# A hybrid decoder layer on eight cores: the first four FFN tiles accumulated together, a contraction tile at a time

## The chip, the cores and the metric

The kernel is one program on the 8 cores of one Trainium2 chip. Each core computes its own 64 tokens of the output; for that it computes the first FFN and the keys and values for all 512 tokens itself, on weights that every core reads. The metric is the device time of the slowest core in microseconds. The median before is 611.71 us.

## The reference, cut to what matters

The layer is FFN, token mixer, FFN, and a last norm. The change touches only the first part:

```
mod = silu(c) @ w_ada + b_ada                     # 9 vectors of 1024: shift, scale, gate for 3 stages
u   = rms_norm(x) * g_ffn1 * (1 + sc1) + sh1      # 512 tokens x 1024
h   = x + 0.5 * gt1 * ((silu(u @ w1_gate) * (u @ w1_up)) @ w1_down)     # hidden width 2816
...                                               # norm, mixer (NSA + sliding window), FFN 2, last norm
```

## The kernel before

Everything of the first FFN is kept transposed: 128 features on the partitions, 512 tokens along the free dimension. `hT` holds x as 8 tiles (contraction tiles, `DT` = 8). The hidden width is 22 FFN tiles of 128, taken as 11 groups of two (`g`, `s`). For precision each weight and each activation is split in two parts of a narrower format, `hi` (a copy on ACT, `split_hi`) and `lo` (the rest, raw - hi, `split_lo`), and each product is three matmuls (`split_terms`): hi hi, lo hi, hi lo. One `gate_up` of an FFN tile is thus 2 parts x 8 contraction tiles x 3 = 48 matmuls of 128 x 512; `down(g)` is 8 output tiles x 2 x 3 = 48, in banks 4 to 7 by turns, and `add_down(g, m)` on DVE adds each output tile to `hT` and frees its bank.

The modulation vectors come from `ada(i)`: one DVE product of a 128 x 1024 tile of w_ada with silu(c) spread over the partitions, with a sum along the row. There are 72 of them, in the order `ADA_ORDER`: shift and scale of stage 1 in turns (16), its gate (8), then the rest, 6 a group. `mod1(t)` makes the shift and the gain column for contraction tile t.

The order of work on each engine is written out by hand; engines wait on semaphores. The opening:

- SP issues vec, x in four pieces of two tiles, c broadcast to 128 partitions, then weights: gu(0,0), ada, gu(0,1), ada and so on. A load waits until its buffer is free, and all loads behind it on SP wait with it.
- ACT squares the 8 tiles of x (L266), DVE adds six of them up (L275), PE sums over the partitions with a column of ones (L289). DVE computes rstd in twelve small steps (`vector_rsqrt`, L318 to L332), PE spreads it over the partitions (L299), ACT copies it out (L662).
- For each tile t: DVE makes ada 2t, 2t + 1 (L831) and mod1 (L838, L841); GpSimd makes xn = hT * rms (L340); ACT makes u_hi and u (L353, L357) from xn, gain and shift; GpSimd makes u_lo (L346). GpSimd also splits the first weight tile (L368).
- PE takes, per contraction tile, 12 matmuls for group 0 and, two tiles behind, 6 for the first tile of group 1 (L1134); then gate_up(1,1), then down(0).

For group g from 2 on, PE does gate_up(g,0), gate_up(g,1), down(g-1). On DVE `hidden` (L858), `hidden_lo` (L864), the weight splits (L368), six ada and eight `add_down` (L869) stand in a fixed order. On ACT stand the silu (L655), `hid_hi` (L659) and the hi parts (L364).

Of the kernel before, what the change touches and what calls it, by code (L numbers as in the profile page):

```python
# [21 lines left out]
F32 = mybir.dt.float32  # L22
# [45 lines left out]
ADA_FIRST = 16  # L68
ADA_EXTRA = 8
ADA_PER_GROUP = 6  # L70
K_TILES = ["kc", "vc", "ks", "kw", "kb"]
# [58 lines left out]
def allocate(nc, ctx):  # L130
# [48 lines left out]
    k.gu_early = [parts(f"gu_early{s}", [P, 2, DT, P], kb, kb + 8) for s, kb in enumerate((150, 182))]  # L179
    k.dn = parts("dn", [P, 2, D], 90, 98)  # L180
    k.dn_last = parts("dn_last", [P, 2, D], 58, 66)
# [8 lines left out]
    k.ada_extra = [at(f"ada_extra{j}", [P, D], F32, kb) for j, kb in enumerate((166, 170, 174, 178, 118, 122, 126, 198))]  # L190
# [11 lines left out]
    k.norm1 = norm_buffers(k, 1, sq=90, total=98, xn=(106, 108, 110), u32=(112, 114, 116), ss=(4,), bc=(5,))  # L202
# [168 lines left out]
def build(nc, a):  # L371
    with ExitStack() as ctx:
# [3 lines left out]
        n1, n2 = k.norm1, k.norm2  # L376
# [5 lines left out]
        s_ada_raw = [S(f"ada_in{j}") for j in range(ADA_RING + ADA_EXTRA)]  # L382
        s_ada_used, s_rms1 = S("ada_used"), S("rms1_copied")
        s_mod1, s_mod = S("mod1_ready"), S("mod_ready")
# [4 lines left out]
        s_raw_dn = pair("dn_in")  # L389
# [53 lines left out]

        early = ADA_FIRST + 4
        ada_of_group = [[early], list(range(early + 1, 3 * DT))]
        ada_of_group += [list(range(i, i + ADA_PER_GROUP)) for i in range(3 * DT, len(ADA_ORDER), ADA_PER_GROUP)]
        ada_of_group += [[] for _ in range(GROUPS - len(ada_of_group))]

        def ada_buffer(i):

            first = ADA_RING + ADA_EXTRA
            j = i if i < first else (i - first) % ADA_RING
            return j, 1 + (i - first) // ADA_RING if i >= first else 0

        def ada_weights(i):
            j, _ = ada_buffer(i)
            return k.ada[:, j] if j < ADA_RING else k.ada_extra[j - ADA_RING][:, :]

        def gu_parts(g, s):

            return [x[:, :] for x in k.gu_early[s]] if g == 1 else [x[:, s] for x in k.gu]

        def gu_bank(g, s, part):

            return bank[6 + part if (g, s) == (1, 0) else part * 2 + s]
# [28 lines left out]
        with nc.Block() as block:  # L494
            @block.sync
            def _(sp):
                def load_ada(i):
                    j, before = ada_buffer(i)
                    if before:
                        last = max(x for x in range(i) if ada_buffer(x)[0] == j)  # L500
                        sp.wait_ge(s_ada_used, last + 1)
                    sp.dma_start(ada_weights(i), a.w_ada[ADA_ORDER[i]]).then_inc(s_ada_raw[j], 16)

                def load_gu(g, s):
                    if g == 1:
                        sp.wait_ge(s_gu_lo[s], 1)
                    elif g == 2:
                        sp.wait_ge(s_up[s], 1)
                        sp.wait_ge(s_gu_lo[s], 2)
                    elif g >= 1:  # L510
                        sp.wait_ge(s_up[s], g)
                    sp.dma_start(gu_parts(g, s)[0], a.gu1[g * 2 + s]).then_inc(s_raw_gu[s], 16)

                def load_dn(g):
                    last = g == GLAST
                    if last:
                        sp.wait_ge(s_up[0], GROUPS)
                        sp.wait_ge(s_dn_hi, 2 * g)
                    elif g >= 1:
                        sp.wait_ge(s_dn_mm, DT * g)  # L520
                    for s in range(2):
                        sp.dma_start((k.dn_last if last else k.dn)[0][:, s], a.dn1[g * 2 + s])\
                            .then_inc(s_raw_dn[s], 16)
                sp.dma_start(k.vec[:, :], a.vec).then_inc(s_vec, 16)
                xT = a.xT.rearrange("(t p) n -> p t n", p=P)
                for part in range(DT // X_TILES):
                    tiles = slice(part * X_TILES, (part + 1) * X_TILES)
                    sp.dma_start(k.hT[:, tiles], xT[:, tiles]).then_inc(s_x[part], 16)
                sp.dma_start(k.cbc[:, :], a.c.to_broadcast([P, D])).then_inc(s_c, 16)
# [4 lines left out]
                for i in range(2, ADA_FIRST):  # L534
                    if i == 6:
                        load_gu(1, 0)
                    load_ada(i)
                load_gu(1, 1)
                for i in range(ADA_FIRST, 3 * DT):
                    if i == ADA_FIRST + 4:  # L540
                        load_dn(0)
                    load_ada(i)
                load_gu(2, 0)
                for g in range(GROUPS):
                    pieces = [i + ADA_RING for i in ada_of_group[g] if 3 * DT <= i + ADA_RING < len(ADA_ORDER)]
                    for i in pieces[:3]:
                        load_ada(i)
                    if 2 <= g < GLAST:
# [7 lines left out]
                    if 1 <= g < GLAST:  # L556
# [8 lines left out]
                    if g >= 1:  # L565
                        load_dn(g)
# [28 lines left out]
            def _(pool):  # L595
                G = nc.gpsimd
                G.memset(k.ones[:, :], 1.0).then_inc(s_ones, 1)
                pool.wait_ge(s_gu_hi[0], 1)
                raw, hi, lo = gu_parts(0, 0)
# [28 lines left out]
            def _(act):  # L628
                A = nc.scalar
                act.dma_start(k.idF[:, :], a.ident).then_inc(s_idf, 16)  # L630
                for t in range(DT):
                    if t % X_TILES == 0:
                        act.wait_ge(s_x[t // X_TILES], 16)
                    norm_scalar_square(k, n1, act, t)
                act.wait_ge(s_c, 16)
                A.activation(k.cbc[:, :], k.cbc[:, :], ACT.Silu).then_inc(s_csil, 1)

                def gu_hi(g, s):
                    act.wait_ge(s_raw_gu[s], (g + 1) * 16)
# [3 lines left out]
                def dn_hi(g):  # L643
                    raw, hi, _ = k.dn_last if g == GLAST else k.dn
                    if g == GLAST:
                        act.wait_ge(s_up[1], GROUPS)
                    for s in range(2):
                        act.wait_ge(s_raw_dn[s], (g + 1) * 16)
# [11 lines left out]
                gu_hi(0, 0)  # L660
                act.wait_ge(n1.s_bc, 1)
                A.activation(k.rms1[:, :], n1.bc[0][:, :], ACT.Copy).then_inc(s_rms1, 1)  # L662
                gu_hi(0, 1)
                for t in range(DT):
                    act.wait_ge(s_mod1, 2 * t + 2)
                    norm_scalar_modulate(k, n1, act, k.gain[:, 0], k.mod[:, 0:DT], t)
                    if t == 2:
                        gu_hi(1, 0)
                gu_hi(1, 1)
                A.activation(k.warm[:, :], k.ones[:, :], ACT.Silu)  # L670
                for g in range(GROUPS):
                    silu(g, 0)
                    if g >= 2:
                        dn_hi(g - 1)
# [877 lines left out]
```

## Time and profile before

| what | value |
|---|---|
| time, median of 3 runs | 611.71 us (608.78 to 617.11) |
| span of the profiled execution (core 0, slowest) | 607.2 us |
| spans of the eight cores | 603.2 to 607.2 us |
| PE busy | 547.2 us (90%) |
| DVE busy | 341.8 us (56%) |
| ACT busy | 185.3 us (31%) |
| GpSimd busy | 49.8 us (8%) |

The profile gives the span of the execution it recorded, from the first to the last instruction; the time of that very execution is not recorded apart from it, and the median of the runs lies 4.5 us above the span. Times within the profile are microseconds from the start of the span. "Idle before" names who released an instruction that had waited. Matmuls overlap, so the pitch from start to start is their cost and not the duration of one.

### The profile page before, as it was taken

The page shows a single profiled execution, that of the slowest core. Times are in us where ns is not written, and L with a number is a line of the kernel's source. Part 1 is how long each engine was busy: PE and PEld are TensorE (multiplying, and loading weights), DVE is VectorE, ACT ScalarE, POOL GpSimd, SP SyncE. Part 2 cuts the span into 40 slices and gives each one's busy share as a digit, 9 for nine tenths or more (in the row PEclk, how much of TensorE's full clock was granted, in tenths as well). Part 3 has the DMA queues.
Part 4 walks back from the last instruction along what each step waited for, and adds up shares of the span by engine and source line. Part 5 has one row for each costly group of instructions (what it writes and reads, how often), then busy time and mean ns, then how long its engine had stood idle before and what let it go on. Part 6 is the DMA issues. An engine that isn't in the chain of part 4 may idle for free.

```text
span 607.2 us, 6768 instructions; the slowest of 8 cores (603.2 to 607.2 us)
## 1 busy us (share of the span) xinstructions
PE 547.2 (90%) x2740; PEld 405.4 (67%) x2740; DVE 341.8 (56%) x557; ACT 185.3 (31%) x281; POOL 49.8 (8%) x40
## 2 busy tenths in 40 slices
PE   0367999999999999999999999999999998799764
PEld 0346888888888888888888888899696542333122
DVE  2699987666667675867667666586605611300002
ACT  4433342313123222222221342357216760111001
POOL 0465400000000000000000000332100000000000
PEclk9989999999999999999999999999999999799998
DMA  7993886666778776646464432333599999999990
GB/s 238 331 326 116 236 278 183 218 230 184 240 242 263 234 225 249 235 150 223 157 234 144 139 111 97 138 141 139 172 321 338 341 336 336 336 335 341 339 334 21
DMA packets 28510, 140.41 MB, mean 231 GB/s; under 512 B 4288, under 2 KB 4672, under 8 KB 17984
## 3 DMA queue, kind: packets, MB, share of 16 engines
q1 hardware_dynamic: 28336, 139.92, 69.3%
q8 instruction: 21, 0.34, 0.3%
q14 instruction: 9, 0.07, 0.0%
q10 hardware_dynamic: 144, 0.07, 0.0%
HBM read 139.72 MB, written 0.26 MB: 231 GB/s over the span
## 4 chain that ended last, share of the span: by engine, by line
PE 74%; DMA 11%; DVE 10%; ACT 3%; issue 1%; POOL 0%; SPq 0%; DVEq 0%; ACTq 0%
PE bank L1134 37%; PE bank L1152 17%; DMA stream_slot<-in_stream 9%; PE bank L1249 8%; PE bank L1214 4%; PE bank L1242 2%; DMA hT<-in_xT 2%; DVE ada_extra L831 1%; PE bank L1170 1%; DVE stat L329 1%; PE bank L1354 1%; PE bank L289 1%; DVE minus_max L1029 1%; DVE ada_ring L831 1%; DVE h_own L1089 1%
## 5 line engine op out<-in xcount | busy, mean ns | idle before, releaser
L1134 PE MATMUL bank<-u_hi,f_hi_gu 128*128 128x512 f32 x320 | 126.9, 397 | 11.3 <-POOL u_lo L346 11.3
L1134 PE MATMUL bank<-u_lo,f_hi_gu 128*128 128x512 f32 x320 | 126.8, 396 | 0.0
L1134 PE MATMUL bank<-u_hi,f_lo_gu 128*128 128x512 f32 x320 | 126.7, 396 | 0.0
L1134 PEld LDWEIGHTS bank<-u_hi,f_hi_gu 128*128 128x128 f32 x320 | 61.3, 192 | 25.6 <-POOL u_lo L346 12.9
L869 DVE SCALAR_TENSOR_TENSOR hT<-bank,gate,hT 128x512 f32<-128x512 f32 x80 | 58.7, 749 | 33.4 <-PE bank L1152 33.4
L831 DVE SCALAR_TENSOR_TENSOR ada_ring<-ada_ring,c_broadcast 128x1024 f32<-128x1024 f32 x64 | 77.2, 1253 | 0.0
L1134 PEld LDWEIGHTS bank<-u_lo,f_hi_gu 128*128 128x128 f32 x320 | 61.3, 192 | 13.0
L1249 PE MATMUL bank<-stream_slot,u_own 128*64 128x512 f32 (+1 forms) x288 | 63.0, 584 | 7.5 <-DMA stream_slot<-in_stream 6.5
L1134 PEld LDWEIGHTS bank<-u_hi,f_lo_gu 128*128 128x128 f32 x320 | 61.2, 191 | 12.7
L1152 PE MATMUL bank<-f_hid_hi,f_hi_dn 128*128 128x512 f32 x160 | 62.4, 390 | 0.1
L1152 PE MATMUL bank<-f_hid_lo,f_hi_dn 128*128 128x512 f32 x160 | 62.3, 389 | 0.0
L1152 PE MATMUL bank<-f_hid_hi,f_lo_dn 128*128 128x512 f32 x160 | 62.3, 389 | 0.0
L364 ACT ACTIVATE f_hi_gu<-f_raw_gu 128x2048 fp32r<-128x2048 f32 x20 | 38.3, 1914 | 51.7 <-DMA f_raw_gu<-in_gu 51.7
L1249 PEld LDWEIGHTS bank<-stream_slot,u_own 128*64 128x64 f32 x288 | 20.1, 139 | 44.0 <-issue 35.6
L368 DVE TENSOR_TENSOR f_lo_gu<-f_raw_gu,f_hi_gu 128x2048 fp32r<-128x2048 f32 x19 | 44.1, 2319 | 2.7 <-ACT f_hi_gu L364 2.5
L858 DVE TENSOR_TENSOR f_hid<-f_sil,bank 128x512 f32<-128x512 f32 x22 | 15.1, 686 | 50.5 <-PE bank L1134 50.5
L655 ACT ACTIVATE f_sil<-bank 128x512 f32<-128x512 f32 x22 | 13.1, 597 | 98.9 <-PE bank L1134 98.9
L1116 DVE TENSOR_TENSOR f_hid<-f_sil,bank 64x512 f32<-64x512 f32 (+1 forms) x6 | 3.9, 645 | 62.4 <-ACT f_sil L813 62.4
L659 ACT ACTIVATE f_hid_hi<-f_hid 128x512 fp32r<-128x512 f32 x22 | 13.9, 632 | 80.1 <-DVE f_hid L858 80.1
L1152 PEld LDWEIGHTS bank<-f_hid_hi,f_hi_dn 128*128 128x128 f32 x160 | 30.0, 188 | 6.6 <-DVE hT L869 0.5
L1152 PEld LDWEIGHTS bank<-f_hid_lo,f_hi_dn 128*128 128x128 f32 x160 | 30.0, 188 | 6.3
L1152 PEld LDWEIGHTS bank<-f_hid_hi,f_lo_dn 128*128 128x128 f32 x160 | 30.1, 188 | 6.2
(211 smaller groups left out, 700.0 us busy)
## 6 DMA issues: line engine op xcount, KB each, us to landing
stream_slot<-in_stream SPq DMA_DIRECT2D x57, 1024.0 KB, 17.4
ada_ring<-in_w_ada SPq DMA_DIRECT2D x64, 512.0 KB, 5.3
f_raw_gu<-in_gu SPq DMA_DIRECT2D x20, 1024.0 KB, 6.6
f_raw_dn<-in_dn SPq DMA_DIRECT2D x20, 512.0 KB, 4.2
ada_extra<-in_w_ada SPq DMA_DIRECT2D x8, 512.0 KB, 15.4
hT<-in_xT SPq DMA_DIRECT2D x4, 512.0 KB, 8.6
f_raw_gu_early<-in_gu SPq DMA_DIRECT2D x2, 1024.0 KB, 12.6
k_w_raw<-in_wk SPq DMA_DIRECT2D x1, 1536.0 KB, 11.1
```

Source lines behind the costliest of these rows:

```text
L364: k.nc.scalar.activation(hi, raw, ACT.Copy).then_inc(done, 1)
L368: builder.tensor_tensor(lo, raw, hi.bitcast(F32), ALU.subtract).then_inc(done, 1)
L655: A.activation(k.sil[:, s], gu_bank(g, s, 0)[:, :], ACT.Silu).then_inc(s_sil[s], 1)
L659: A.activation(k.hidh[:, g % 2 * 2 + s], k.hid[:, s], ACT.Copy).then_inc(s_hid_hi[s], 1)
L831: V.scalar_tensor_tensor(ada_weights(i), ada_weights(i), 1.0, k.cbc[:, :], ALU.mult, ALU.mult, accum_out=k.mod_raw[:, tile:tile + 1]).then ...
L858: V.tensor_tensor(k.hid[:, s], k.sil[:, s], gu_bank(g, s, 1)[:, :], ALU.mult)\
L869: V.scalar_tensor_tensor(k.hT[:, m], bank[4 + m % 4][:, :], k.gate[:, 0, m:m + 1], k.hT[:, m], ALU.mult, ALU.add).then_inc(s_bank, 1)
L1134: mm = M(out, w, x, start=(kt == 0 and j == 0), stop=(kt == DT - 1 and j == 2))
L1152: mm = M(bank[4 + m % 4][:, :], l, r, start=(s == 0 and j == 0), stop=(s == 1 and j == 2))
L1214: mm = M(bank[i if i < 2 else i + 2][:, start:start + cols.stop - cols.start], w, x, start=(kt == 0 and j == 0), stop=(kt == DT - 1 and j ...
L1242: mm = M(bank[V_BANK[tt]][:, 0:w], x, v, start=(kt == 0 and j == 0), stop=(kt == DT - 1 and j == 2))
L1249: mm = M(out[h * OWN:(h + 1) * OWN, 0:n], x, w[:, h * n:(h + 1) * n], start=first, stop=last, skip_group_check=True)
```

## The change

- Groups 0 and 1 (four FFN tiles, eight products) are accumulated together: for each contraction tile kt PE does all 24 matmuls, in eight banks. The weights of these four tiles lie in DRAM as 8 slices of 512 KB, one per contraction tile (`gu_first`), and go through 5 buffers. ACT makes the hi part of a slice, DVE the lo part.
- The squares of x go straight to PE, four fp32 matmuls of one column per tile; DVE's additions are gone. Ahead of that PE spreads the c row over the partitions (two fp32 matmuls of 512 columns with a row of ones; ACT applies silu on the way out) and does 12 fp32 products of the identity that nothing reads (`WARM`).
- GpSimd does nothing in the opening but two memsets. DVE makes y = hT * gain * rms in one operation, ACT u_hi = y + shift, DVE u_lo = y + shift - u_hi; ACT's second pass (u) is gone.
- The gain column is made of two operations without a wait between them; 1 + the constant part is made once for all tiles.
- x lies in DRAM so that each piece is 4 KB a partition.
- down(0) comes after both tiles of group 2, directly ahead of down(1); on DVE the eight gate ada (16 to 23), six more, the weight splits and hidden(2,0), hidden(2,1) stand before add_down(0, m).
- w_ada goes round 12 buffers all along (4 + 8 before, with only 4 after the first round).

The diff, cut to its core:

```diff
+FIRST = 4
+SLICES = 5
+WARM = 12
...
             def gu_bank(g, s, part):
-            return bank[6 + part if (g, s) == (1, 0) else part * 2 + s]
+            return bank[(4 if g == 1 else 0) + part * 2 + s]
...
SP:
-                load_gu(0, 0)
-                load_ada(0)
-                load_ada(1)
-                load_gu(0, 1)
...
+                sp.dma_start(k.vec[:, :], a.vec).then_inc(s_vec, 16)
+                for kt in range(DT):
+                    load_ada(2 * kt)
+                    load_ada(2 * kt + 1)
+                    load_slice(kt)          # from kt = 5 on: sp.wait_ge(s_step, kt - SLICES + 1)
+                load_gu(2, 0)
+                load_gu(2, 1)
+                load_dn(0)
+                for i in range(2 * DT, ADA_GATE):
+                    load_ada(i)
+                load_dn(1)                  # sp.wait_ge(s_up[1], 2)
GpSimd:
-                split_lo(G, lo, raw, hi, s_gu_lo[0])
-                pool.wait_ge(s_rms1, 1)
-                norm_xn(k, n1, pool, G, k.rms1[:, :], 0)
-                for t in range(DT):
-                    if t + 1 < DT:
-                        norm_xn(k, n1, pool, G, k.rms1[:, :], t + 1)
-                    norm_low(k, n1, pool, G, t)
ACT:
+                slice_hi(0)
                 for t in range(DT):
+                    act.wait_ge(s_y1, t + 1)
+                    A.activation(k.uh[:, t], k.y1[t % 3][:, :], ACT.Identity, bias=k.mod[:, t:t + 1])
+                    if t == 0:
+                        A.activation(k.rms1[:, :], bank_bc1[:, :], ACT.Copy).then_inc(s_rms1, 1)
+                    if t + 1 < DT:
+                        slice_hi(t + 1)
+                gu_hi(2, 0)
+                silu(0, 0)
+                silu(0, 1)
+                hid_hi(0, 0)
+                silu(1, 0)
+                hid_hi(0, 1)
+                silu(1, 1)
+                hid_hi(1, 0)
+                hid_hi(1, 1)
+                gu_hi(2, 1)
+                dn_hi(0)
+                silu(2, 0)
+                dn_hi(1)
+                gu_hi(3, 0)
+                silu(2, 1)
+                act.wait_ge(s_dn_mm, DT)
+                hid_hi(2, 0)
+                hid_hi(2, 1)
+                gu_hi(3, 1)
DVE:
+                vector_rsqrt(k, dve, s_chain1, bank_ss1[:, 0:QT], k.rstd[:, :], s_rstd1)
+                dve.wait_ge(s_csil, 2)
+                ada(0)
+                ada(1)
+                mod1(0)
                 for t in range(DT):
+                    first_y(t)
+                    slice_lo(t)
+                    first_low(t)
+                    if t + 1 < DT:
+                        ada(2 * t + 2)
+                        ada(2 * t + 3)
+                        mod1(t + 1)
+                gu_lo(2, 0)
+                for g in range(2):
+                    for s in range(2):
+                        hidden(g, s)
+                        hidden_lo(g, s)
+                gu_lo(2, 1)
+                dn_lo(0)
+                for i in range(2 * DT, ADA_GATE):
                     ada(i)
+                (the gate column of stage 1)
+                for i in pieces[:3]:
+                    ada(i)
+                hidden(2, 0)
+                dn_lo(1)
+                for i in pieces[3:]:
+                    ada(i)
+                hidden(2, 1)
+                for m in range(DT):
+                    add_down(0, m)
+                hidden_lo(2, 0)
+                hidden_lo(2, 1)
+                gu_lo(3, 0)
+                for m in range(DT):
+                    add_down(1, m)
+                gu_lo(3, 1)
PE:
+                for h in range(2):
+                    M(bank[h][:, :], k.ones_row[:, :], k.c_row[:, h * HALF:(h + 1) * HALF], start=True, stop=True)
+                for _ in range(WARM):
+                    M(bank[3][:, 0:P], k.idF[:, :], k.idF[:, :], start=True, stop=True)
+                for t in range(DT):
+                    pe.wait_ge(s_sq1, t + 1)
+                    for q in range(QT):
+                        mm = M(bank_ss1[:, q:q + 1], k.sq1[:, t % 4, q * P:(q + 1) * P], k.ones[:, :], ...)
...
+                for kt in range(DT):
+                    pe.wait_ge(s_slice_lo, kt + 1)
+                    pe.wait_ge(s_ul1, kt + 1)
+                    for f in range(FIRST):
+                        for part in range(2):
+                            (three matmuls into gu_bank(f // 2, f % 2, part))
+                for g in range(2, GROUPS):
+                    for s in range(2):
+                        pe.wait_ge(s_gu_lo[s], g - 1)
                         pe.wait_ge(s_sil[s], g)
                         gate_up(g, s, range(DT), (0,))
                         pe.wait_ge(s_hid[s], g)
                         gate_up(g, s, range(DT), (1,))
+                    if g == 2:
+                        down(0)
                     down(g - 1)
```

In `down`, output tile m waits for add_down of the tile four before it, from the fifth tile of down(0) on: `if g or m >= 4: pe.wait_ge(s_bank, g * DT + m - 3)`. This is as before.

## Rows read from the trace of the kernel before

**Rows 1.** Spans and granted clock of the cores: the slowest core.

```profile
core 0: 607.2 us, clock 0.984
```

**Rows 2.** The chain that ended last: start us, length us, what.

```profile
15.25 3.56 PE bank L289 x16
20.23 4.36 DVE stat L329
...
57.53 31.84 PE bank L1134 x132
89.37 10.88 PE bank L1152 x48
...
401.60 0.80 PE bank L289 x8
...
539.26 55.55 DMA stream_slot<-in_stream x2
```

**Rows 3.** Waits, first 110 us: total us, times, longest us.

```profile
ACT u_hi L353 <- DVE gain L841: 24.8, 7, 6.4
...
PE bank L1134 <- POOL u_lo L346: 11.3, 3, 6.5
```

**Rows 4.** Timeline of the opening: start us, us, engine, line, operation [idle before].

```profile
0.74 0.38 SPq L524 DMA_DIRECT2D vec<-in_vec  x1
...
13.75 1.15 ACT L266 ACTIVATE sq<-hT 128x512 f32<-128x512 f32 x2 [0.82 <-DMA hT<-in_xT]
...
25.20 0.16 DVE L332 SCALAR_TENSOR_TENSOR rstd<-stat 128x4 f32<-128x4 f32 x1
...
25.41 2.08 PE L299 MATMUL bank<-identF,rstd 128*128 128x128 f32 x8 [6.62 <-DVE rstd L332]
...
26.43 1.22 DVE L831 SCALAR_TENSOR_TENSOR ada_ring<-ada_ring,c_broadcast 128x1024 f32<-128x1024 f32 x1
...
27.69 0.16 DVE L838 TENSOR_TENSOR mod<-mod_raw,vec 128x2 f32<-128x2 f32 x1
...
34.02 0.79 PE L1134 MATMUL bank<-u_hi,f_hi_gu 128*128 128x512 f32 x1 [6.52 <-POOL u_lo L346]
...
34.97 2.29 DVE L831 SCALAR_TENSOR_TENSOR ada_ring<-ada_ring,c_broadcast 128x1024 f32<-128x1024 f32 x1
...
57.53 0.50 PE L1134 MATMUL bank<-u_hi,f_hi_gu 128*128 128x512 f32 x1 [2.53 <-POOL u_lo L346]
```

**Rows 5.** DMA issues of the first 30 us: count, KB each, us to landing.

```profile
vec<-in_vec SPq DMA_DIRECT2D x1, 56.5 KB, 2.3
```

**Rows 6.** Stretches: busy us of each engine, granted clock (PEclk), DMA share, GB/s.

```profile
34.00:38.00 4.00, 3.98 (x9) 3.14 (x10) 3.93 (x7) 0.30 (x1) 2.18 (x1) 1.00 1.01 335
...
46.00:54.00 8.00, 7.53 (x33) 5.91 (x33) 7.93 (x9) 1.52 (x2) 4.95 (x3) 1.00 0.55 200
...
58.00:60.00 2.00, 2.00 (x8) 1.58 (x7) 2.00 (x4) 1.22 (x2) 0.73 (x1) 0.65 0.00 0
60.00:62.00 2.00, 2.00 (x7) 1.52 (x6) 1.97 (x3) 0.30 (x1) 1.62 (x1) 0.50 0.49 109
```

**Rows 7.** Timeline of DVE, 70 to 100 us, beside a PE without gaps.

```profile
79.30 2.36 DVE L368 TENSOR_TENSOR f_lo_dn<-f_raw_dn,f_hi_dn 128x1024 fp32r<-128x1024 f32 x2 [0.26 <-ACT f_hi_dn L364]
...
88.67 2.29 DVE L368 TENSOR_TENSOR f_lo_gu<-f_raw_gu,f_hi_gu 128x2048 fp32r<-128x2048 f32 x1
90.88 0.68 DVE L858 TENSOR_TENSOR f_hid<-f_sil,bank 128x512 f32<-128x512 f32 x1
92.25 0.69 DVE L864 TENSOR_TENSOR f_hid_lo<-f_hid,f_hid_hi 128x512 fp32r<-128x512 f32 x1 [0.70 <-ACT f_hid_hi L659]
92.86 2.74 DVE L869 SCALAR_TENSOR_TENSOR hT<-bank,gate,hT 128x512 f32<-128x512 f32 x4
```

**Rows 8.** Groups of ACT instructions, the first 110 us: busy us, mean ns.

```profile
L364 ACT ACTIVATE f_hi_gu<-f_raw_gu 128x2048 fp32r<-128x2048 f32 x4 | 7.6, 1912 | 6.6 <-DMA f_raw_gu<-in_gu 6.6
L353 ACT ACTIVATE u_hi<-xn,mod,gain 128x512 fp32r<-128x512 f32 x8 | 6.5, 815 | 24.8 <-DVE gain L841 24.8
```

More of the change, by code:

```diff
@@ L381, in build @@
         s_csil = S("c_silu")
-        s_ada_raw = [S(f"ada_in{j}") for j in range(ADA_RING + ADA_EXTRA)]
+        s_ada_raw = [S(f"ada_in{j}") for j in range(ADA_BUFS)]
         s_ada_used, s_rms1 = S("ada_used"), S("rms1_copied")
+        s_c_spread = S("c_spread")
+        s_sq1, s_ss1, s_chain1, s_rstd1, s_bc1 = (S(f"n1_{x}") for x in ("sq", "sums", "chain", "rstd", "bc"))
+        s_y1, s_uh1, s_ul1 = (S(f"n1_{x}") for x in ("y", "uh", "ul"))
+        s_slice_in = [S(f"first_in{j}") for j in range(SLICES)]
+        s_slice_hi, s_slice_lo, s_step = S("first_hi"), S("first_lo"), S("first_step")
+        bank_ss1, bank_bc1 = bank[7], bank[6]
         s_mod1, s_mod = S("mod1_ready"), S("mod_ready")
@@ L497, in load_ada @@
                 def load_ada(i):
[L498 to L502, printed above, removed]
-                def load_gu(g, s):
[L505 to L510, printed above, removed]
+                    if i >= ADA_BUFS:
+                        sp.wait_ge(s_ada_used, i - ADA_BUFS + 1)
@@ L538, in _ @@
[L538 to L545, printed above, removed]
+                    sp.dma_start(k.hT[:, tiles], a.xT[:, tiles]).then_inc(s_x[part], 16)
+                sp.dma_start(k.vec[:, :], a.vec).then_inc(s_vec, 16)
@@ L643, in dn_hi @@
                 def dn_hi(g):
[L644 removed]
+                    raw, hi, _ = dn_parts(g)
                     if g == GLAST:
@@ L669, in _ @@
-                gu_hi(1, 1)
-                A.activation(k.warm[:, :], k.ones[:, :], ACT.Silu)
-                for g in range(GROUPS):
+                    act.wait_ge(s_y1, t + 1)
+                    A.activation(k.uh[:, t], k.y1[t % 3][:, :], ACT.Identity, bias=k.mod[:, t:t + 1]).then_inc(s_uh1, 1)
+                    if t == 0:
+                        A.activation(k.rms1[:, :], bank_bc1[:, :], ACT.Copy).then_inc(s_rms1, 1)
+                    if t + 1 < DT:
+                        slice_hi(t + 1)
@@ L871, in _ @@
                 dve.wait_ge(s_vec, 16)
-                for t in range(1, DT - 1):
-                    norm_sum(k, n1, dve, V, t)
-                dve.wait_ge(n1.s_sqmm, 1)
-                vector_rsqrt(k, dve, n1.s_chain, n1.ss[0][:, 0:QT], k.rstd[:, :], n1.s_rstd)
-                for t in range(DT):
-                    ada(2 * t)
-                    ada(2 * t + 1)
-                    mod1(t)
-                    if t == 0:
-                        gu_lo(0, 1)
-                    if t == 3:
-                        gu_lo(1, 0)
@@ L884, in _ @@
-                for i in range(ADA_FIRST, early - 2):
-                    ada(i)
-                gu_lo(1, 1)
-                for i in range(early - 2, early):
-                    ada(i)
-                for g in range(GROUPS):
+                V.scalar_tensor_tensor(k.gain[:, 0], k.vec[:, DT:2 * DT], 1.0, k.vec[:, V_G:V_G + DT], ALU.add, ALU.mult)\
+                    .then_inc(s_mod1, 1)
+                dve.wait_ge(s_ss1, DT)
+                vector_rsqrt(k, dve, s_chain1, bank_ss1[:, 0:QT], k.rstd[:, :], s_rstd1)
@@ L909, in _ @@
-                    if 1 <= g < GLAST:
+                    dn_lo(g - 1)
+                    for i in pieces[3:]:
+                        ada(i)
+                    if g < GLAST:
                         gu_lo(g + 1, 0)
@@ L912, in _ @@
                     hidden_lo(g, 1)
[L913 to L916 removed]
                     if g == GLAST:
                         dn_lo(g)
[L919 to L922 removed]
+                    for m in range(DT):
+                        add_down(g - 1, m)
+                    if g < GLAST:
                         gu_lo(g + 1, 1)
@@ new lines, in _ @@
+                for t in range(DT):
+                    pe.wait_ge(s_sq1, t + 1)
+                    for q in range(QT):
+                        mm = M(bank_ss1[:, q:q + 1], k.sq1[:, t % 4, q * P:(q + 1) * P], k.ones[:, :],
+                               start=(t == 0 and q == 0), stop=(t == DT - 1), skip_group_check=True)
+                    mm.then_inc(s_ss1, 1)
+                pe.wait_ge(s_rstd1, 1)
+                for q in range(QT):
+                    mm = M(bank_bc1[:, q * P:(q + 1) * P], k.rstd[:, q:q + 1].to_broadcast([P, P]), k.idF[:, :],
+                           start=True, stop=True)
```

236 lines of the change are left out of this document (123 added, 113 removed).

## The prediction

> **What bounds the kernel now.** I read the span of each core first, then the chain that ended last in order of time, then the waits and the timeline of the opening, then stretches of it for clock and DMA. The profiled execution spans 607.2 us on core 0 [rows 1]. The median of the runs is 611.7, so 4.5 us are taken to lie around the span, and the sum below is made against 607.2 and carried over one for one. The chain [rows 2] has three parts. Up to 57.53 it changes engine at nearly every step: input, squares, rstd, ada products, GpSimd. From 57.53 to the last gate_up PE never stops: 132 matmuls in 31.84 us, then down (48 matmuls in 10.88 us, 0.2267 us each) and gate_up (96 at the same pace) in turn, 32.64 us a group. The last part is a weight stream whose slots are freed by PE, the longest wait being 55.55 us. Every transfer of that stream waits for an event on PE that comes after the last gate_up, so when PE reaches 383 us earlier the whole tail moves with it, and a microsecond saved in the opening is a microsecond of the kernel.
>
> So the price of the opening is how late PE is at one place: the 192 matmuls of the first four FFN tiles are done at 89.37 us, while at 0.2267 us they are 43.5 us of work. They begin at 34.02 [rows 4], and PE then waits for GpSimd's u_lo, 11.3 us in the whole opening; ACT before that waits 24.8 us for the gain column of DVE [rows 3]. The supply of u tiles sets the pace.
>
> **Before the first product.** *Sums of squares.* Removed are six additions on DVE; added are 8 tiles of 4 fp32 matmuls with one column. The trace has this at two paces: 16 records (two tiles' worth) in 3.56 us at 15.25, that is 1.78 a tile, and 8 records in 0.80 us at 401.60, behind dense work [rows 2]. Which one holds depends on the clock, and the change puts work ahead: the spread of c (two fp32 products of 512 columns) and 12 warming products of 128 columns. Four fp32 products of 128 columns took 2.08 us at the slow pace [rows 4], 0.52 each, so 512 columns are about 2.1. The c row is issued first; the vec transfer in its place is issued at 0.74 and landed 2.3 us later [rows 4, 5], so PE starts near 3.0 and ends the spread at 7.2. PE's first burst ran 4 us at the slow pace before it sped up: 9 matmuls in 34 to 38 us, 0.44 us each, where the column of the granted clock reads 1.00 all the same [rows 4, 6]; by that the warming products run at 0.26 and end at 10.3. Then 8 tiles at 0.80 are 6.4 us: 16.7. The squares don't hold this up: the last pair of x tiles was waited for until 13.75 [rows 4], with a 512 KB broadcast of c in the same queue, which is gone, and ACT needs 0.6 us a tile. By the slow pace for everything (12 x 0.52, 8 x 1.78) the sums would end at 27.6. I take 16.7, because here, as at 401.60, dense work stands right before; both ends are kept.
>
> *rstd.* Before, one step of its chain took 4.36 us instead of 0.16 while GpSimd split a weight tile beside it [rows 2]. GpSimd is empty now, so 12 steps of 0.2 us are 2.4: rstd at 19.2, against 25.36 before [rows 4]. Then DVE: two ada products and two small operations, 2.8 us by the pitch of the old ones [rows 4] (this covers the broadcast product on PE, 2.08 at the slow pace, and the lateness of the first slice: 2.1 MB of x and 1.5 MB of ada and slice at 335 GB/s [rows 6] are there near 16); y 0.7, slice_lo 1.18, low 0.68 [rows 7]. ACT's u_hi (0.815 [rows 8]) lies beside slice_lo. PE starts at 24.65, against 34.02.
>
> **The eight steps.** Each gives PE 24 matmuls, 5.44 us. DVE per step: 2.8 for ada and mod1, 0.68 y (the STT pitch, 2.74 for four), 1.18 slice_lo (half of 2.36), 0.68 low [rows 7]: 5.35 us. The eight slice_lo replace four splits of 2.29 us and the same bytes [rows 7]. The step fits under PE's only because no GpSimd work is left: an ada product took 2.29 us next to it (34.97) against 1.22, at a pitch of 1.15, without (26.43) [rows 4]. ACT has 0.8 + 1.05 a step. DMA has 1.5 MB a step, 4.7 us at 335 GB/s, and everything up to ada 11 and slice 4 is issued without a wait, which keeps the queues full to about 38 us; slice 5 waits for PE's first step (32 us), with ada 12 behind it on SP, wanted by DVE only near 48. PE comes in cold once more: in its first 4 us it does 9 matmuls instead of 17.6, 1.9 us lost [rows 6]. That loss gives DVE a lead of 1.9 us, so that its steps could take 0.27 us more each before PE felt it. Sum: 43.5 + 1.9 = 45.4, end E = 70.05 against 89.37. Gain 19.3. Bounds for the feed: 0, or 8 x 0.5 us if each DVE operation costs 0.1 more than its pitch, less the lead: 2 us.
>
> **The down product later.** PE now does gate_up(2,0), gate_up(2,1), down(0), down(1). The work is the same, so only waits count. DVE after its last low, in times from E: gu_lo(2,0) is done at -4.1; the first up bank closes at -4.1; four rounds of hidden, hid_hi on ACT, hidden_lo at 2.0 us a round (90.88 to 92.86 [rows 7]) and 0.6 for the ACT order end at +4.5. gu_hi(2,1) stands behind them on ACT (1.91 [rows 8]), so gu_lo(2,1) ends at 8.0; PE wants it at 10.9. dn_lo(0) 2.36: 10.4. Eight ada products 9.2: 19.6. gate 0.4: 20.0. Three ada 3.45, hidden(2,0) 0.65, dn_lo(1) 2.3, three ada 3.45, hidden(2,1) 0.65: 30.5. Only then add_down(0,0), free at 31.3. PE is at down(0) at 21.8 and fills its four banks 4 to 7 by 27.2; the fifth output waits for that first add_down. So a new wait of 4.1 us appears, on PE's path, behind DVE's list; ada 16 to 26 and dn(1) land well before they are used and don't lengthen it. In this trace an idle time of PE of 2.53 us before 57.53 [rows 4] was followed by a spell at the half clock, 0.65 and 0.50 of the clock in 58 to 60 and 60 to 62 [rows 6]: 3.4 us at 1.2 GHz instead of 2.4, 1.7 us lost. The stall costs 5.8 in all. After it, add_down(1,0) has gu_lo(3,0) and two hidden_lo ahead of it and is free about 5 us after down(0) ends, just when PE's fifth output of down(1) wants it (5.4): no second stall, with 0.4 us to spare. Bounds: nothing, if DVE is 4 us better; 7.7, if the lead of 1.9 us that DVE brings out of the steps is used up there.
>
> Loads of group 3 and later wait for PE events in the same order as before and stay at the same distance from their use.
>
> **Sum.** 89.37 - 70.05 - 5.8 = 13.5 us. Span 593.7, time 598.
>
> **Rivals.** (1) *The sums stay on the slow clock.* For it: one-column products are little work, and a burst of them at 15.25 was slow for all its 3.56 us. Against it: dense products precede. If the warming doesn't hold at all, rstd moves from 19.2 to 30.1 and the gain is 2.6: 609; if half of the tiles are slow, 4 us later: 602. (2) *DVE is ready in time*, so the down product doesn't wait: gain 19.3, 592. Against it: the list above is 4 us long over its need, with every term from a row. (3) *PE's clock falls at each step*. For it: idle of 2.5 us did it here. Against it: DVE keeps ahead, so a step needs no idle time. Seven more spells of 1.7 us are 11.9, gain 1.6: 610. (4) *Slower: the clock stays at 1.2 GHz over the whole phase.* The place is the eight steps, the price 4.0/9 = 0.44 us a matmul instead of 0.2267, so 39 us over the forecast less the 1.9 counted already: 635. It decides from about 65 slow matmuls of 192 on (13.5 us at 0.21 each). Against it: the old steps use the same cycling of four banks and ran at the full clock from 46 to 54 us [rows 6]. (5) *It doesn't do what it says*: if the products still wait for x or for ada transfers as they do for GpSimd now, the start is as late as before; the gain is then that of the steps only.
>
> The Trainium skill (TensorE: Matmul & The Clock Gate, "A second HAM failure mode: psum-queue depth-cycling") speaks against this change: products that cycle through PSUM banks each iteration let PE idle briefly and often, and its clock goes up and down. The change cycles through eight banks in place of four. By that rule rival 3 or 4 would come; from 46 to 54 us this trace shows such products over four banks at the full clock, and a fall only behind whole idle stretches, so it has their small chances.
>
> **Chances.** Forecast 0.52 (its own spread 594 to 602), rival 1 0.19 in full or half, rival 2 0.15, rival 3 0.05, rival 4 0.03, other mis-sizing 0.06. The range reaches over the forecast and rival 2 and half of rival 1: 591 to 607. About 2% (12.2 us, limit 599.5) is what a measurement of this kernel can tell from no change. The forecast lies just beyond, so 0.34 of its 0.52 and rival 2 make faster, with a little of the rest: 0.51. Slower by over 2% is rival 4 and a part of the unnamed: 0.05. The rest, 0.44, is within.
>
> **What the profile would show.** Right: last square sum near 17 and 0.1 us a record; rstd steps all 0.16; first L1134-like product near 25; 192 products done near 70; PE idle of some 4 us in down(0), released by hT of DVE, and a clock fall behind it; the rest of the kernel unchanged and 13 us early. Wrong: sums records of 0.22 us; idle time of PE within the steps released by low or slice_lo; a granted clock under 0.9 there; no wait in down(0); a wait for bank or weights in group 3 or later, which I hold to be none.

## The result and the profile after

The changed kernel took 0.9902 of the time of the kernel before (95% interval 0.9885 to 0.9919): on the 611.7 us of the prediction that is 605.7, 6.0 us less, where 13.5 were forecast. The direction was right and less than half of the size came. The profiled execution of the changed kernel was disturbed on cores 6 and 7, as were 15 of the 16 executions of e9 and e11 below (609.7 to 619.2 us; the other took 585.84), which have no ratio for that reason; the changed kernel is read from its core 0 (span 599.2 us), which was not.

The chain that ended last, core 0 of the changed kernel, start us, length us, what:

```profile
2.57 3.75 PE bank L1236 x4
6.32 5.33 PE bank L1240 x24
11.64 10.44 PE bank L1244 x64
24.36 2.39 DVE ada_ring L853 x4
29.97 42.89 PE bank L1264 x177
...
127.32 21.76 PE bank L1191 x96
149.08 10.88 PE bank L1210 x48
...
551.32 29.62 DMA stream_slot<-in_stream
```

L1236 is the spread of c, L1240 the warming, L1244 the square sums, L1264 the products of the first four FFN tiles, L1191 gate_up, L1210 down. The products of group 3 (gate_up(3,0) and gate_up(3,1), one piece of 96) begin at 127.32. In the kernel before they begin after down(0), group 2 and down(1), 43.52 us behind the 89.37 of [rows 2]; its chain on core 0 has the piece as

```profile
132.89 21.76 PE bank L1134 x96
```

From there to the last gate_up both chains are the same pieces of 21.76 and 10.88 us, so PE gains 5.6 us, all of it in the first 127 us, and the 6.0 us of the ratio are about that. The span of core 0 is shorter by more, 8.0 us. The other 2.4 us arise behind that point, in the weight stream at the end, and don't count as an effect of the change: from the start of group 3 to the end of the span the cores of either kernel take between 470 and 475 us (cores 6 and 7 of the changed one left out).

What TensorE waited for in the first 130 us (total us, times, longest us), to be set against the 11.3 us for GpSimd in [rows 3]:

```profile
PE bank L1210 <- DVE hT L911: 4.6, 1, 4.6
...
PE bank L1264 <- DVE u_lo L878: 3.4, 1, 3.4
...
PE bank L1236 <- DMA c_row<-in_c: 2.6, 1, 2.6
...
PE bank L1249 <- DVE rstd L341: 2.4, 1, 2.4
```

L1264 waits once, before its first product, and never in the eight steps. The new wait of 4.6 us is for the first add_down in down(0).

Stretches of core 0 (busy us and count of PE, PEld, DVE, ACT, GpSimd, then granted clock, DMA share, GB/s), the counterpart of [rows 6]. PEld is the loading of weights. An fp32 product shows as two records, and a record that crosses the edge of a stretch counts in both:

```profile
8.00:9.00 1.00, 1.00 (x7) 1.00 (x7) 0.00 (x0) 0.00 (x0) 0.00 (x0) 1.00 0.82 262
...
12.00:13.00 1.00, 1.00 (x11) 1.00 (x11) 0.00 (x0) 0.47 (x1) 0.00 (x0) 1.00 0.86 290
...
14.00:15.00 1.00, 1.00 (x10) 1.00 (x10) 0.11 (x1) 0.63 (x1) 0.00 (x0) 0.91 0.99 328
15.00:16.00 1.00, 1.00 (x7) 1.00 (x6) 0.00 (x0) 0.63 (x1) 0.00 (x0) 0.50 1.02 324
...
30.00:35.00 5.00, 5.00 (x12) 3.94 (x13) 4.93 (x10) 1.77 (x3) 0.00 (x0) 0.50 1.02 324
...
108.00:112.00 4.00, 3.98 (x9) 3.17 (x10) 2.69 (x4) 0.00 (x0) 0.00 (x0) 0.50 0.89 309
```

Here is where the time went. The warming runs to its end at the slow pace, 6 to 7 records a microsecond. From 11.5 to 14.8 us the sums run at the full pace, 10 to 11 records. Then the granted clock falls to 0.50 while PE shows no idle time at all, and the rest of the sums run at 6 to 7 records. They end at 22.1 instead of the forecast 16.7. All eight cores show the fall with PE busy, between 12.6 and 14.8 us; core 2 has it here:

```profile
11.00:12.00 1.00, 1.00 (x12) 1.00 (x11) 0.00 (x0) 0.44 (x1) 0.00 (x0) 1.00 0.88 175
13.00:14.00 1.00, 1.00 (x6) 1.00 (x7) 0.17 (x1) 0.38 (x2) 0.00 (x0) 0.50 0.98 352
```

The clock is low again in the first 5 us of the FFN and after the wait in down(0).

DVE around that wait, timeline of core 0:

```profile
95.77 0.17 DVE L944 TENSOR_SCALAR gate<-mod 128x8 f32<-128x8 f32 x1
...
100.02 2.35 DVE L377 TENSOR_TENSOR f_lo_dn_early<-f_raw_dn_early,f_hi_dn_early 128x1024 fp32r<-128x1024 f32 x2
...
103.84 1.23 DVE L853 SCALAR_TENSOR_TENSOR ada_extra<-ada_extra,c_broadcast 128x1024 f32<-128x1024 f32 x1 [0.33 <-DMA ada_extra<-in_w_ada]
...
105.46 1.23 DVE L853 SCALAR_TENSOR_TENSOR ada_extra<-ada_extra,c_broadcast 128x1024 f32<-128x1024 f32 x1 [0.39 <-DMA ada_extra<-in_w_ada]
...
106.61 0.68 DVE L900 TENSOR_TENSOR f_hid<-f_sil,bank 128x512 f32<-128x512 f32 x1
```

The list is the one that the prediction wrote down. Two waits for w_ada, 0.33 and 0.39 us, are new. They correct a statement made ahead of the prediction, in the list of the change: the changed kernel passes w_ada through 8 buffers (a ring of 4 and 4 more), not 12. So the load of ada 24 waits until ada 16 is done at 87.4 us, and those of ada 28 and 29 land just too late.

### The profile page after: what moved, and what is told of

Same layout as the page of the kernel before. It is cut to its first block, busy times and chain, and to the rows that moved or that the text cites. A ratio compares the mean times of both kernels' runs of the same rounds, so it can differ in the third digit from the quotient of the medians.

```text
span 610.7 us, 6916 instructions; the slowest of 8 cores (596.0 to 610.7 us)
## 1 busy us (share of the span) xinstructions
PE 581.7 (95%) x2816; PEld 424.2 (69%) x2816; DVE 331.5 (54%) x573; ACT 179.3 (29%) x276; POOL 18.5 (3%) x24
## 4 chain that ended last, share of the span: by engine, by line
PE 86%; DVE 7%; ACT 2%; DMA 2%; issue 1%; DVEq 0%
PE bank L1191 29%; PE bank L1330 19%; PE bank L1210 17%; PE bank L1264 7%; PE bank L1295 4%; PE bank L1323 2%; DMA ada_extra<-in_w_ada 2%; PE bank L1244 2%; PE bank L1228 1%; DVE ada_ring L853 1%; PE bank L1435 1%; PE bank L1240 1%; PE bank L1419 1%; PE bank L1404 1%; PE bank L1236 1%
## 5 line engine op out<-in xcount | busy, mean ns | idle before, releaser
L1191 PE MATMUL bank<-u_hi,f_hi_gu 128*128 128x512 f32 x288 | 112.0, 389 | 0.0
L1191 PE MATMUL bank<-u_hi,f_lo_gu 128*128 128x512 f32 x288 | 112.0, 389 | 0.0
L1191 PE MATMUL bank<-u_lo,f_hi_gu 128*128 128x512 f32 x288 | 112.0, 389 | 0.0
L1330 PE MATMUL bank<-stream_slot,u_own 128*64 128x512 f32 (+1 forms) x288 | 73.1, 664 | 1.0 <-DVE u_own L1165 1.0
L1210 PE MATMUL bank<-f_hid_hi,f_hi_dn 128*128 128x512 f32 x144 | 57.4, 399 | 4.8 <-DVE hT L911 4.7
L1191 PEld LDWEIGHTS bank<-u_hi,f_hi_gu 128*128 128x128 f32 x288 | 54.1, 188 | 11.3
L1191 PEld LDWEIGHTS bank<-u_lo,f_hi_gu 128*128 128x128 f32 x288 | 54.1, 188 | 11.2
L1191 PEld LDWEIGHTS bank<-u_hi,f_lo_gu 128*128 128x128 f32 x288 | 54.1, 188 | 11.2
L1210 PE MATMUL bank<-f_hid_lo,f_hi_dn 128*128 128x512 f32 x144 | 57.0, 396 | 0.0
L1210 PE MATMUL bank<-f_hid_hi,f_lo_dn 128*128 128x512 f32 x144 | 57.0, 396 | 0.0
L853 DVE SCALAR_TENSOR_TENSOR ada_extra<-ada_extra,c_broadcast 128x1024 f32<-128x1024 f32 x36 | 43.0, 1221 | 23.3 <-DMA ada_extra<-in_w_ada 23.3
L853 DVE SCALAR_TENSOR_TENSOR ada_ring<-ada_ring,c_broadcast 128x1024 f32<-128x1024 f32 x36 | 42.9, 1220 | 19.7 <-DMA ada_ring<-in_w_ada 19.6
L1210 PEld LDWEIGHTS bank<-f_hid_hi,f_hi_dn 128*128 128x128 f32 x144 | 27.7, 192 | 11.9 <-DVE hT L911 6.0
L1210 PEld LDWEIGHTS bank<-f_hid_lo,f_hi_dn 128*128 128x128 f32 x144 | 27.6, 192 | 5.8
L1210 PEld LDWEIGHTS bank<-f_hid_hi,f_lo_dn 128*128 128x128 f32 x144 | 27.6, 192 | 5.7
## 6 DMA issues: line engine op xcount, KB each, us to landing
f_raw_first<-in_gu_first SPq DMA_DIRECT2D x8, 512.0 KB, 11.3
```

What stands on the lines that cost most here:

```text
L853: V.scalar_tensor_tensor(ada_weights(i), ada_weights(i), 1.0, k.cbc[:, :], ALU.mult, ALU.mult, accum_out=k.mod_raw[:, tile:tile + 1]).then ...
L1191: mm = M(out, w, x, start=(kt == 0 and j == 0), stop=(kt == DT - 1 and j == 2))
L1210: mm = M(bank[4 + m % 4][:, :], l, r, start=(s == 0 and j == 0), stop=(s == 1 and j == 2))
L1330: mm = M(out[h * OWN:(h + 1) * OWN, 0:n], x, w[:, h * n:(h + 1) * n], start=first, stop=last, skip_group_check=True)
```

## The experiments

All ratios are to the kernel before, with 95% intervals; the changed kernel stands at 0.9902.

**e1: no warming.**

```diff
-WARM = 12
+WARM = 0
```

> The 12 warming products are left out; nothing reads their result. Against the kernel before, the changed kernel stands at 0.9902. Theory (one-column products cannot hold TensorE's clock, so the warming buys three tiles at the full clock and costs 5.3 us ahead of them): sums start behind the first square, near 7.5 us, run at 1.45 to 1.8 us a tile all through, and end between 19 and 22 us instead of 22.1; ratio 0.985 to 0.990. Rival (the warming pays for itself): without it the sums end past 23 us, ratio 0.992 or more.

Measured: 0.9897 (0.9861 to 0.9934), the same as with it. The sums start at 7.8 and end at 21.6. The chain:

```profile
7.82 13.80 PE bank L1244 x64
...
29.52 42.05 PE bank L1264 x177
```

All 64 records at the slow pace, 1.73 us a tile. The warming takes 5.3 us ahead of the sums and gives back 3.4 in them, and while it runs the first tiles of squares wait for PE. As placed it is worth nothing.

**e2: six ada products behind down(1).**

```diff
                 dve.wait_ge(s_mod, 2)
-                pieces = ada_of_group[2]
-                for i in pieces[:3]:
-                    ada(i)
                 hidden(2, 0)
                 dn_lo(1)
-                for i in pieces[3:]:
-                    ada(i)
                 hidden(2, 1)
...
                 gu_lo(3, 1)
+                for i in ada_of_group[2]:
+                    ada(i)
```

> On DVE the six ada products of group 2 (24 to 29) stand behind down(1)'s additions and gu_lo(3,1) instead of ahead of add_down(0,0). Theory (the wait in down(0) is DVE's list): add_down(0,0) comes about 7 us earlier, TensorE's idle time of 4.6 us in down(0) and the slow spell of 5.7 us behind it (2.8 us lost) go, 7.4 us in all; ratio 0.978. Rival (DVE's work is only moved): a wait of the same size appears in group 3 or 4, or w_ada loads come late; ratio near 0.990.

Measured: 0.9782 (0.9719 to 0.9845). Group 3 starts at 121.65 on the slowest core (119.0 to 121.7 on the others) instead of 127.32, and no later wait appears. What is late next shows on ACT:

```profile
101.16 1.92 ACT L373 ACTIVATE f_hi_gu<-f_raw_gu 128x2048 fp32r<-128x2048 f32 x1 [15.08 <-DMA f_raw_gu<-in_gu]
102.98 0.58 ACT L665 ACTIVATE f_sil<-bank 128x512 f32<-128x512 f32 x1
```

gu_hi(3,0) waits for its weights, and silu(2,1), whose bank was filled several us before, stands behind it; through hidden(2,1) it holds add_down(0,0). PE still waits 1.5 us.

**e3: square tiles added on DVE, as before the change.**

```diff
+                for t in range(1, DT - 1):
+                    dve.wait_ge(s_sq1, t + 1)
+                    if t > 1:
+                        dve.wait_ge(s_sum1, t - 1)
+                    V.tensor_tensor(k.sum1[:, :], k.sq1[:, 0] if t == 1 else k.sum1[:, :], k.sq1[:, t % 4],
+                                    ALU.add).then_inc(s_sum1, 1)
...
-                for t in range(DT):
+                for last in range(2):          # the sum of tiles 0 to 6, then tile 7
```

> Six of the eight square tiles are added on DVE as in the kernel before, TensorE sums two tiles only; all else is as in the changed kernel. Theory (the square sums on TensorE cost the 5 us by which the start is late): last square near 13.5, sums end between 15.8 (full clock) and 17.8 us (slow) instead of 22.1, first product of the FFN 4.3 to 6.3 us earlier; ratio 0.980 to 0.983. Rival (x, c or ada land late and would hold the start anyway): first product no earlier than 28 us, ratio 0.987 or more.

Measured: 0.982 (0.9737 to 0.9904). The chain:

```profile
2.50 10.64 DMA hT<-in_xT
...
13.83 0.70 DVE sq_sum L919
14.58 3.58 PE bank L1256 x16
...
26.05 42.58 PE bank L1276 x177
```

The sums end at 18.2 though they run at the slow pace, and the FFN starts at 26.05, 3.9 us earlier than in the changed kernel. The last tiles of x, which land at 13.14, now set the start of the sums; c and ada are there in time. So the square sums on PE made 3.9 us of the late start. The interval of the ratio reaches up to that of the changed kernel, so as a time this gain isn't shown; in the traces the cores are apart, with group 3 starting at 118.8 to 122.7 us against 125.2 to 127.3 in the changed kernel.

**e4: filler products between the sums.**

```diff
                     mm.then_inc(s_ss1, 1)
+                    for _ in range(2 if t < DT - 1 else 0):
+                        M(bank[3][:, 0:P], k.idF[:, :], k.idF[:, :], start=True, stop=True)
```

> Two more fp32 products of 128 columns, which nothing reads, behind each tile of square sums but the last. Theory (the clock falls because one-column products are too little work): the granted clock stays 1.00 through the sums; a tile takes 0.8 + 0.45 us, the sums end near 21 us instead of 22.1; ratio 0.987 to 0.990. Rival (the clock falls for another reason, for instance the number of instructions or the load of all cores at once): it falls near 14.6 us as before, a tile then takes 1.45 + 0.9 us, the sums end past 26 us; ratio 0.996 or more.

Measured: 0.9975 (0.9942 to 1.0008), the rival's case. The windows:

```profile
14.00:16.00 2.00, 2.00 (x18) 2.00 (x18) 0.00 (x0) 1.04 (x2) 0.00 (x0) 0.92 0.98 328
16.00:18.00 2.00, 2.00 (x12) 2.00 (x11) 0.00 (x0) 0.42 (x2) 0.00 (x0) 0.50 0.97 330
```

These are of core 1, the slowest. Its clock falls a microsecond later than without filler and stays down; the FFN starts at 35.92. On six of the eight cores it falls at 16.4 to 17.5 us, later than on any core without filler, and the FFN starts near 32.7, still behind the 29.97 of the changed kernel. So the filler delays the fall and costs more than it gives; with it, too, no core kept the clock through the sums.

**e5: three edits together.** e2 and e3, and on ACT:

```diff
-                gu_hi(3, 0)
                 silu(2, 1)
+                gu_hi(3, 0)
```

> Three edits together: square tiles added on DVE (as e3), ada 24 to 29 behind down(1) (as e2), and on ACT silu(2,1) ahead of gu_hi(3,0), since in e2 gu_hi(3,0) waited for its transfer to 101 us and held silu(2,1), hidden(2,1) and add_down(0,0), 1.5 us of waiting on TensorE. Theory (the losses are separate places of one chain and add up): 3.9 us from the start, 7.4 us from down(0), of which e2 left 1.5 us that now goes too; no wait of TensorE in down(0); 17 to 18.5 us under the kernel before, ratio 0.970 to 0.973. Rival (an earlier start only meets the next wait, of DMA or DVE): e3 and e2 don't add, ratio 0.977 or more.

Measured: 0.9733 (0.9703 to 0.9762). The chain has no gap left after the start of the FFN:

```profile
26.60 46.44 PE bank L1273 x192
73.05 21.76 PE bank L1196 x96
94.81 21.76 PE bank L1215 x96
116.57 21.76 PE bank L1196 x96
```

116.57 against 127.32: 10.75 us, of which 3.4 come from the start and 7.4 from down(0). The ratio lies just above the theory's 0.970 to 0.973, and its interval excludes the rival's 0.977. The losses stood in one chain at separate places, and they add up.

**e6: warming up to the sums.** e5 with WARM = 24.

> As e5 with 24 warming products instead of 12, so that dense work reaches up to the sums at 14.6 us. Theory (what stands right before the sums sets their pace): the warming ends near 14, the two tiles of sums run at 0.85 a tile instead of 1.8, the FFN starts 1.5 to 2 us earlier than in e5; ratio 0.967 to 0.970. Rival (the clock falls near 15 us whatever stands there, or fp32 warming doesn't hold it): the granted clock is 0.50 in the sums, start as in e5 or later, ratio as e5.

Measured: 0.9705 (0.9671 to 0.9739). Warming ends at 13.6 and the sums begin a microsecond later:

```profile
14.60 1.96 PE bank L1253 x16
...
24.45 46.71 PE bank L1273 x192
```

1.96 us instead of 3.58 in e3 for the same 16 records: a short run of sums behind dense work does get the full pace. The first FFN product comes at 23.1 to 24.7 us on the eight cores, at 25.4 to 26.6 in e5. The ratio itself lies just outside the theory's 0.967 to 0.970 and its interval takes in e5's 0.9733, so what this gains in time isn't settled by it.

**e7: warming before the FFN.** e5 and, behind the spread of rstd:

```diff
                 mm.then_inc(s_bc1, 1)
+                for _ in range(7):
+                    M(bank[3][:, 0:P], k.idF[:, :], k.idF[:, :], start=True, stop=True)
```

> As e5 with 7 more warming products in the idle time between the spread of rstd and the first FFN product. Theory (the clock of the FFN's first 5 to 7 us is low because TensorE idles 3.4 us there): the first FFN products run at the full pace earlier, 1 to 2.5 us are won, ratio 0.967 to 0.971. Rival (3 us of such products don't raise the clock, or they only delay the start): ratio as e5 or 0.001 above.

Measured: 0.9684 (0.9654 to 0.9714). The same four microseconds of e5 and of e7:

```profile
28.00:32.00 4.00, 4.00 (x11) 3.11 (x10) 3.93 (x8) 1.67 (x2) 0.00 (x0) 0.50 0.98 370
```

```profile
28.00:32.00 4.00, 4.00 (x19) 3.34 (x18) 3.93 (x8) 1.68 (x2) 0.00 (x0) 1.00 1.04 320
```

The 192 products take 43.8 us, which is their work, instead of 46.4. DVE's step is short enough to feed that pace. The ratio lies in the theory's range, and its interval excludes e5's 0.9733.

**e8: the slices' lo parts on GpSimd,** in the changed kernel.

```diff
 GpSimd:
+                for kt in range(DT):
+                    pool.wait_ge(s_slice_hi, kt + 1)
+                    raw, hi, lo = (x[:, kt % SLICES] for x in k.first)
+                    split_lo(G, lo, raw, hi, s_slice_lo)
 DVE:
                     first_y(t)
-                    slice_lo(t)
                     first_low(t)
```

> The changed kernel with the lo parts of the eight slices made by GpSimd instead of DVE. Theory (GpSimd beside DVE costs more than it takes off DVE): DVE's ada products take 2.3 us where they run beside GpSimd's split of 2.2 us, the step grows from 5.20 us to 5.4 to 6.5 us and passes TensorE's 5.44 us; ratio 0.992 to 1.005. Rival (one split a step fits beside DVE): the step falls to 4.1 us, nothing changes on TensorE, ratio 0.989 to 0.991.

Measured: 1.0064 (1.0042 to 1.0087), a little beyond the theory's 1.005: the interference was larger than expected. Timeline of a step:

```profile
30.20 2.65 POOL L377 TENSOR_TENSOR f_lo_first<-f_raw_first,f_hi_first 128x1024 fp32r<-128x1024 f32 x1 [7.95 <-ACT f_hi_first L373]
...
30.53 3.39 DVE L857 SCALAR_TENSOR_TENSOR ada_ring<-ada_ring,c_broadcast 128x1024 f32<-128x1024 f32 x1
```

The chain of the same core:

```profile
34.30 0.76 DVE y L876
36.59 4.49 DVE ada_extra L857 x4
41.43 0.76 DVE y L876
```

Taking 1.18 us off DVE makes the second ada product 3.39 us long instead of 1.22, and y follows y after 7.13 us, above PE's 5.44. PE then waits 10.8 us for u_lo, in seven pieces. The rows show more than a slowdown: the ada product starts at 30.53, GpSimd's split ends at 32.85, and the product ends 1.07 us behind that, which is nearly its whole length when alone. It made hardly any progress beside the split. An empty GpSimd is what makes DVE's long step fit: this one operation on it costs 10 us (1.0064 against 0.9902).

**e9, e11: e5 with both warmings.**

> e5 with both warmings: 24 products up to the sums (e6) and 7 between the spread of rstd and the FFN (e7). Theory (the two act at different places of the chain): FFN starts near 24.4 us as in e6 and its 192 products take 43.8 us as in e7, 2.0 and 2.7 us better than e5; ratio 0.965 to 0.968. Rival (only the longer of the two counts, DVE's step of 5.20 us then being the bound): ratio as e7, 0.968 or more.

> The same kernel as e9, which gave no ratio of undisturbed runs; its one undisturbed run took 585.84 us. Theory and rival as for e9: 0.965 to 0.968 if both warmings count, 0.968 or more if only the longer does.

Neither has a ratio, as said above. The chain on core 2 of e9 (span 582.7 us) reads:

```profile
24.92 43.80 PE bank L1275 x192
68.72 21.76 PE bank L1196 x96
90.48 21.76 PE bank L1215 x96
112.24 21.76 PE bank L1196 x96
```

112.24 is 1.6 us before e7's 113.81 and 4.3 before e5's 116.57. Cores differ by 2 us here, so one core proves little: group 3 starts at 112.3 to 114.5 on the eight cores of e7, at 112.2 and 112.4 on cores 2 and 3 of e9, and at 111.2 to 112.8 on the six cores of e11 that ran the FFN at the full clock up to there. In the opening both warmings count, then. As a time of the kernel this is not shown; e7 is the fastest version with a measured ratio, 3.2% under the kernel before and faster than the changed kernel.

**e10: down(0) back ahead of group 2.**

```diff
+                down(0)
                 for g in range(2, GROUPS):
...
-                    if g == 2:
-                        down(0)
                     down(g - 1)
...
 DVE:
+                for m in range(DT):
+                    add_down(0, m)
+                gu_lo(2, 1)
```

> The changed kernel with down(0) back ahead of group 2, on ACT and DVE too: dn_lo(0), the gate ada and add_down(0, m) stand ahead of gu_lo(2,1). Theory (DVE's list sets the gate, wherever down(0) stands): TensorE waits some 8 us for dn_lo(0) and 5 us for the first add_down, each with a slow spell of up to 2.8 us behind it, 18 us in place of 7.7; ratio 1.003 to 1.010. Rival (moving down(0) was worth nothing or cost time): ratio 0.990 or less.

Measured: 1.0049 (1.0022 to 1.0076). On ACT dn_hi(0) moved ahead of gu_hi(2,1) with it. PE waits 7.1 us for dn_lo(0) and twice for an addition, 6.4 us. Moving down(0) behind group 2 is worth up to 1.5% within this opening: it lets 21.8 us of products run while DVE makes the gate. Up to, because the order of loads was left as it is: the second addition waited for, 3.3 us in down(1), is late behind a w_ada load that took 11.4 us, and four of the eight cores start group 3 near 138 us, the other four near 131.

## Why the prediction was wrong

Step by step, prediction against core 0:

| step | predicted | measured |
|---|---|---|
| warming ends | 10.3 | 11.5 |
| square sums end | 16.7 | 22.1 |
| rstd ready | 19.2 | 24.4 |
| first FFN product | 24.65 | 29.97 |
| DVE per step | 5.35 | 5.20 |
| 192 products | 45.4 | 46.1 |
| wait in down(0) | 4.1 | 4.6 |
| slow spell and the rest lost behind it | 1.7 | 3.1 |
| gain at group 3 | 13.5 | 5.6 |

**The step that failed** is "Then 8 tiles at 0.80 are 6.4 us: 16.7", with the reason "here, as at 401.60, dense work stands right before". Dense work did stand before, and the first tiles did run at nearly that price, 0.89 us each with records 0.111 us apart; but the price is good only as long as the clock stays up. The row at 401.60 [rows 2] is a single tile, too short to show how long that is. Here the clock fell at 14.8 us, 3.3 us into the sums and without any idle time of PE; 33 of the 64 records came 0.213 us apart, the sign of being wrong that the prediction had named, and the sums took 10.4 us. Of the 4.0 us over the forecast 3.4 are the low clock and the rest the somewhat longer pitch. The warming was mis-sized too: it was to speed up at 7 us and ran at the slow pace to its end at 11.5, another 1.2 us. (That pace was 0.43 us a product; the 0.52 came from a row of four products that holds the length of the last one too.) Together these make the start 5.3 us late, two thirds of the 7.9 us that are missing. e3 shows it from the other side: with the long run of sums gone the start is 3.9 us earlier; e6 shows that a short run behind dense work gets 1.96 us for two tiles, and e1 that the warming as placed is worth nothing. Rival 1 had this as a mechanism, with 602 for half of the tiles slow, and 0.19 of the chances; it deserved more, since the only longer run of such sums in the trace, the 3.56 us at 15.25 [rows 2], was slow from end to end, though it had no dense work ahead of it. Why the clock falls under these products is open: e5 shows only that idle time in their place does no better, as on its core 0 PE idles from 11.5 to 15.2 us and the clock falls at 15.2.

**What was right.** rstd without the GpSimd stall takes 2.4 us (twelve steps from 22.10 to 24.44), and PE starts 5.5 us behind it, as added up. The eight steps never make PE wait, and DVE's step is 5.20 us, as the pitch of each of its operations is a little below what [rows 4] and [rows 7] gave. The rule on cycling through PSUM banks, from the Trainium skill, which stood against this change (TensorE: Matmul & The Clock Gate, "A second HAM failure mode: psum-queue depth-cycling"), did not show: e7 ran the 192 products over eight banks in 43.8 us at a granted clock of 1.00.

**The wait in down(0)** was named with its place, its cause and its size: 4.1 against 4.6, the difference being about the two waits for w_ada, since the prediction counted on more buffers than there are. e2, which moves six ada products, takes it away but for 1.5 us, and e5 the rest. The slow spell was mis-sized: 1.7 us was taken from a spell of 3.4 us; here it lasted 5.7 us at 0.43 us a product, 2.8 us lost. The whole passage from the end of the 192 products to group 3 has 7.7 us more than its work. The prediction let the wait and its spell cost 5.8.

**The sum.** 5.3 us at the start, 0.7 in the first products and 1.9 at down(0) are 7.9; 13.5 - 7.9 = 5.6, the gain that the chain shows. The size was wrong mainly because one term was, and a forecast so close to the bound of a clear gain had no room for it.

## What to carry to other kernels

A duration read from one short row is a price for one short row: before multiplying it by eight, look for the longest stretch of the same work in the trace and read its pace. Work that looks free on TensorE because the engine is idle is not free if it stands on the chain and its products are small; the same additions on an idle DVE cost 3.9 us less here. When a change fills one engine's list, write the list down in order with its times against the need of the next engine, as that found the wait in down(0); then move what nobody needs yet behind what somebody waits for.

## What the runs showed of the hardware

- TensorE's clock can fall with the engine busy throughout: at 14.8 us on core 0, 3.4 us after the pace had risen, and on all eight cores between 12.6 and 14.8 us, in a run of one-column fp32 products. The Trainium skill (TensorE: Matmul & The Clock Gate, "What's actually happening") has the clock set by how busy the engine has recently been. This trace doesn't bear that out by the profile's busy time, as PE was busy for 1.00 of 1.00 us in the microsecond of the fall and in each one before it back to 7 us. What in these products lets the clock fall stays open.
- The column of the granted clock reads 1.00 before its first change even where the pace is the slow one: in e1 it reads 1.00 from 8 to 20 us while PE makes 11 records in each 2 us, and the changed kernel makes the same 11 records at 0.50 from 18 to 20. In the opening the pace has to be read from counts.
- How soon the pace rises differs from core to core and between the two kinds of products. The 128-column fp32 products of the warming raised it 6.8 to 8.9 us after the first product of the spread (8.8 on core 0); the 512-column products of the FFN did so 3.2 to 5.6 us after their first, in the kernel before (4.1 on core 0, the row that the prediction used) and in the changed one (5.3 on core 0).
- Beside a split on GpSimd an operation of DVE can come nearly to a stop. In e8 the ada product took 3.39 us instead of 1.22. In the kernel before, one small step of rstd took 4.35 us instead of 0.16; it starts 0.2 us behind the split and ends with it:

```profile
20.05 4.51 POOL L368 TENSOR_TENSOR f_lo_gu<-f_raw_gu,f_hi_gu 128x2048 fp32r<-128x2048 f32 x1 [19.21 <-ACT f_hi_gu L364]
20.23 4.35 DVE L329 TENSOR_TENSOR stat<-stat 128x4 f32<-128x4 f32 x1
```

  The Trainium skill (GPSIMD Engine Reference, "Specifications") states that GpSimd shares its SBUF interfaces with VectorE, with contention for VectorE instructions that have two SBUF inputs; both of these have, and the traces agree.
